# Attention heads in pairs, each with its own bank, and values that fill two column groups of TensorE

### What is the reference?

```python
logits = jnp.einsum('bqhd,bqkd->bqhk', qb, kg).astype(jnp.float32) * scale      # branch A, on the selected keys
p = jax.nn.softmax(logits, axis=-1)
return jnp.einsum('bqhk,bqkd->bqhd', p.astype(v.dtype), vg)
...
logits = jnp.einsum('bqhd,bkhd->bhqk', qb, k).astype(jnp.float32) * scale       # branch B
logits = jnp.where(causal[None, None], logits + decay, -jnp.inf)
p = jax.nn.softmax(logits, axis=-1)
return jnp.einsum('bhqk,bkhd->bqhd', p.astype(v.dtype), v)
```

### Which lines change?

Two heads, u = 0 and 1, form a pair p. Head u always uses bank u for its score and bank 2 + u for its transposes. TensorE's order in one iteration is score(p, 0), transposes(p-1, 0), score(p, 1), transposes(p-1, 1), values of pair p-2. A score waits until the exponential of the same bank's previous head is done. The queries lie once, without zero rows; a score contracts over the 64 rows of its head. The values become the stationary operand (64 columns) and the transposed probabilities move (128 columns); the two heads of a pair write partitions 0 to 63 and 64 to 127 of one bank, so the output comes out transposed. The division moves behind this: VectorE takes the reciprocal of the row sums, TensorE spreads them over partitions with six small products per six heads, ScalarE copies these to SBUF, and VectorE multiplies straight into `oT`. The three transposes and the ScalarE copy per six heads are gone, and so are the four clearing writes of GpSimd per layer. The removed loops of the three engines are those of the listing above and are left out here.

```diff
-        place["slot2_rest"] = (place["slot2"][0] + KEYS * 2, SLOT * 4 - KEYS * 2)
-        aq_odd = sb("aq_odd", [P, 3, NTOK], over="slot2_rest")
-        bq_odd = sb("bq_odd", [P, 3, NTOK], over="slot3")
-        aqP = [qk[:, 0:3 * NTOK].rearrange("p (b n) -> p b n", b=3), aq_odd]
+        aq = qk[:, 0:3 * NTOK].rearrange("p (b n) -> p b n", b=3)
         pooled = [qk[0:HD, 0:512], oTf[0:HD, 1024:1536]]
         poolw = qk[0:HD, 512:1024].rearrange("p (g d) -> p g d", g=4)
         hist = qk[0:HIST, 1024:1280]
         hTf = hT[:, :, :].rearrange("p k n -> p (k n)")
-        bqP = [hTf[:, 0:3 * NTOK].rearrange("p (b n) -> p b n", b=3), bq_odd]
+        bq = hTf[:, 0:3 * NTOK].rearrange("p (b n) -> p b n", b=3)
         bkT = hTf[:, 3 * NTOK:3 * NTOK + 3 * KEYS].rearrange("p (b n) -> p b n", b=3)
         akT = hTf[:, 3 * NTOK + 3 * KEYS:3 * NTOK + 4 * KEYS]
-        probs = [pp[:, 0, i, :] for i in range(2)]
-        probsT = [pp[:, 1, i, :] for i in range(2)]
+        probs = [[pp[:, i, u, :] for u in range(2)] for i in range(2)]
+        probsT = [[z[:, 0:4, c:c + P] for c in pair_at] for pair_at in ((AQ, AQ + P), (AQ + 2 * P, IQ))]
+        recip = slots[:, 3, 1024:1408].rearrange("p (q n) -> p q n", q=3)
         poolm = pp[:, :, :, :].rearrange("p a b n -> p (a b) n")
...
-                pool.memset(bqP[0][HD:P, :, :], 0.0).then_inc(q_clear, 1)
-                pool.memset(aqP[0][HD:P, :, :], 0.0).then_inc(q_clear, 1)
-                pool.memset(aqP[1][0:HD, :, :], 0.0).then_inc(q_clear, 1)
...
-                pool.memset(bqP[1][0:HD, :, :], 0.0).then_inc(q_clear, 1)
...
+                base, pbase, tbase = NATT * L, NPAIR * L, NTM * L
+
+                def score(p, u):
+
+                    t, m, h = items[2 * p]
+                    r, w = ROWS[t], KW[t]
+                    keys, head = slice(KCOL[t], KCOL[t] + w), slice(u * HD, (u + 1) * HD)
+                    if p:
+                        pe.wait_ge(p_ready, base + 2 * p - 1 + u)
+                    qT, kT = (aq[head, h // 2, tok(t)], akT[head, keys]) if m == 0 else (bq[head, h // 2, tok(t)], bkT[head, h // 2, keys])
+                    last = mm(ps[0:r, u, 0:w], qT, kT, start=True, stop=(m == 0))
+                    if p == 3 and u == 0:
+                        last.then_inc(block_begun, 1)
+                    if m:
+                        mm(ps[0:r, u, 0:w], sel[0:3 * 32, h + u:h + u + 1].to_broadcast([3 * 32, r]), negcum3[:, keys],
+                           start=False, stop=False)
+                        last = mm(ps[0:r, u, w - r:w], identb[0:r, 0:r], cmask[0:r, 0:r], start=False, stop=True)
+                    last.then_inc(s_ready, 1)
+
+                def turn(p, u):
+
+                    t, m, h = items[2 * p]
+                    r = ROWS[t]
+                    pe.wait_ge(p_ready, base + 2 * p + 1 + u)
+                    if p:
+                        pe.wait_ge(pt_evac, base + 2 * p - 1 + u)
+                    for b, (c0, kr, _) in enumerate(key_blocks(t)):
+                        last = nc.tensor.transpose(ps[0:kr, 2 + u, b * P:b * P + r], probs[p % 2][u][0:r, c0:c0 + kr], ident[0:r, 0:r])
+                    last.then_inc(pt_ready, 1)
+
+                def value_pair(p):
+
+                    t, m, h = items[2 * p]
+                    tm, r = p // 3, ROWS[t]
+                    pe.wait_ge(pt_evac, base + 2 * p + 2)
+                    if h == 0 and tm:
+                        pe.wait_ge(rs_evac, tbase + tm)
+                    blocks = key_blocks(t)
+                    for b, (_, kr, src) in enumerate(blocks):
+                        for u in range(2):
+                            if src == "past":
+                                v = past[:, HD:2 * HD] if m == 0 else past[:, 576 + (h + u) * HD:576 + (h + u + 1) * HD]
+                            else:
+                                c = AV if m == 0 else BV + (h + u) * HD
+                                v = z[0:kr, src, c:c + HD]
+                            last = mm(ps[u * HD:(u + 1) * HD, 4 + tm % 2, h // 2 * P:h // 2 * P + r], v,
+                                      probsT[p % 2][u][0:kr, b, 0:r], start=(b == 0), stop=(b == len(blocks) - 1))
+                    last.then_inc(pv_done, 1)
+
+                def spread_sums(tm):
+
+                    r = ROWS[items[tm * AH][0]]
+                    pe.wait_ge(rinv_ready, tbase + tm + 1)
+                    if tm:
+                        pe.wait_ge(ot_evac, tbase + tm)
+                    for h in range(AH):
+                        u, q = h % 2, h // 2
+                        last = mm(ps[u * HD:(u + 1) * HD, 4 + (tm + 1) % 2, q * P:q * P + r],
+                                  rinv[0:r, tm % 2, h:h + 1].to_broadcast([r, HD]), ident[0:r, 0:r], start=True, stop=True)
+                    last.then_inc(rs_ready, 1)
+
+                for p in range(NPAIR + 2):
+                    for u in range(2):
+                        if p < NPAIR:
+                            score(p, u)
+                        if 1 <= p <= NPAIR:
+                            turn(p - 1, u)
+                    if p >= 2:
+                        value_pair(p - 2)
+                    if p % 3 == 0 and p:
+                        spread_sums(p // 3 - 1)
...
                     if kind == "a":
-                        A(aqP[0][0:HD, :, tok(t)], src[0:HD, 0:3, :], ACT.Copy, scale=HD ** -0.5)
-                        A(aqP[1][HD:P, :, tok(t)], src[HD:P, 0:3, :], ACT.Copy, scale=HD ** -0.5)
+                        A(aq[:, :, tok(t)], src[:, 0:3, :], ACT.Copy, scale=HD ** -0.5)
                         A(akT[0:HD, keycol(t)], src[0:HD, 3, :], ACT.Copy)
                         A(akT[HD:P, keycol(t)], src[0:HD, 3, :], ACT.Copy).then_inc(at_evac_act, 1)
                     else:
                         A(bkT[:, :, keycol(t)], src[:, 0:3, :], ACT.Copy).then_inc(at_evac_act, 1)
 
+                base, tbase = NATT * L, NTM * L
+
+                def recip_copy(tm):
+
+                    r, bank = ROWS[items[tm * AH][0]], 4 + (tm + 1) % 2
+                    act.wait_ge(rs_ready, tbase + tm + 1)
+                    if tm:
+                        act.wait_ge(ot_evac, tbase + tm)
+                    A(recip[:, :, 0:r], ps[:, bank, 0:3 * P].rearrange("p (q n) -> p q n", q=3)[:, :, 0:r], ACT.Copy).then_inc(rs_evac, 1)
+
+                for p in range(NPAIR):
+                    t, m, h = items[2 * p]
+                    r, w, tm = ROWS[t], KW[t], p // 3
+                    if p % 3 == 1 and p > 1:
+                        recip_copy(tm - 1)
+                    if p >= 2:
+                        act.wait_ge(pt_ready, base + 2 * p - 2)
+                    for u in range(2):
+                        i = 2 * p + u
+                        act.wait_ge(mx_ready, base + i + 1)
+                        A(probs[p % 2][u][0:r, 0:w], ps[0:r, u, 0:w], ACT.Exp, bias=nmax[0:r, i % 12:i % 12 + 1],
+                          scale=1.0 if m else -1.0, accum_out=rsum[0:r, tm % 2, h + u:h + u + 1]).then_inc(p_ready, 1)
+                recip_copy(NTM - 1)
...
-                        for half, rows_ in enumerate((slice(0, HD), slice(HD, P))):
-                            last = V.tensor_scalar(bqP[half][rows_, :, tok(t)], src[rows_, 0:3, 0:ROWS[t]], HD ** -0.5, None, ALU.mult)
-                        last.then_inc(at_evac_dve, 1)
+                        V.tensor_scalar(bq[:, :, tok(t)], src[:, 0:3, 0:ROWS[t]], HD ** -0.5, None, ALU.mult).then_inc(at_evac_dve, 1)
 
                 for f in range(KD):
                     dve.wait_ge(b_ready, 24 * L + f + 1)
                     gate = gT[:, 2 * KD + f, :]
                     V.tensor_tensor(halves(gate), pair(f % 4), halves(gate), ALU.mult).then_inc(b_evac, 1)
 
+                base, pbase, tbase = NATT * L, NPAIR * L, NTM * L
+                for p in range(NPAIR + 2):
+                    if p < NPAIR:
+                        t, m, h = items[2 * p]
+                        r, w = ROWS[t], KW[t]
+                        for u in range(2):
+                            i = 2 * p + u
+                            dve.wait_ge(s_ready, base + i + 1)
+                            out, low = ps[0:r, u, 0:w], nmax[0:r, i % 12:i % 12 + 1]
+                            if m == 0:
+                                V.tensor_tensor_reduce(out, out, amask[0:r, MOFF[t]:MOFF[t] + w], -1.0, -LOWEST, ALU.add, ALU.min,
+                                                       accum_out=low).then_inc(mx_ready, 1)
+                            else:
+                                V.tensor_reduce(low, out, AX.X, ALU.max, negate=True).then_inc(mx_ready, 1)
+                    if p % 3 == 0 and p:
+                        tm = p // 3 - 1
+                        r = ROWS[items[tm * AH][0]]
+                        dve.wait_ge(p_ready, base + 2 * p)
+                        V.reciprocal(rinv[0:r, tm % 2, :], rsum[0:r, tm % 2, :]).then_inc(rinv_ready, 1)
+                    if 1 <= p <= NPAIR:
```

(76 more changed lines are left out.)

### What does the profiler show before the change?

One profiled execution on the slowest core, in us unless ns is written; L12 is line 12 of the kernel. 1 busy time (PEld: TensorE's weight loads), 2 busy tenths in 40 slices (PEclk: granted clock), 3 DMA queues, 4 the chain that ended last, 5 costly groups with the idle time before them and its releaser, 6 DMA issues.

```text
span 2169.6 us, 43856 instructions
## 1 busy us (share of the span) xinstructions
PE 2084.1 (96%) x17037; PEld 1835.1 (85%) x17037; DVE 1120.2 (52%) x2207; ACT 885.6 (41%) x1675; POOL 440.4 (20%) x280
## 2 busy tenths in 40 slices
PE   6999999999999999999999999999999999999994
PEld 5777999777999999999888999778978888888873
DVE  4043943555543333334145923655356767766778
ACT  5334322331242222223334322331267777777764
POOL 1333432000000000000334431000041333222352
PEclk8999999988999999999999999989999999999997
DMA  9774221602243233223553230002388888888882
GB/s 319 249 249 133 86 89 40 200 1 73 78 117 92 66 105 99 67 81 96 193 193 119 78 97 20 15 1 84 103 280 283 264 299 276 283 278 281 272 299 95
DMA packets 227502, 328.35 MB, mean 151 GB/s; under 512 B 7806, under 2 KB 150796, under 8 KB 226812
## 3 DMA queue, kind: packets, MB, share of 16 engines
q1 hardware_dynamic: 219072, 303.41, 42.8%
q0 software_dynamic: 5632, 18.41, 2.6%
q10 hardware_dynamic: 2668, 4.71, 0.6%
HBM read 310.29 MB, written 26.16 MB: 155 GB/s over the span
## 4 chain that ended last, share of the span: by engine, by line
PE 90%; DVE 4%; ACT 2%; issue 2%; DMA 2%; POOL 0%; ACTq 0%; DVEq 0%; SPq 0%; POOLq 0%
PE ps L1558 18%; PE ps L1171 16%; PE ps L1521 11%; PE ps L1112 10%; PE ps L1019 6%; PE ps L1543 5%; PE ps L1496 4%; PE ps L1332 3%; PE ps L1318 3%; PE ps L1041 2%; PE ps L1296 2%; PE ps L1480 2%; PE ps L1461 1%; PE ps L986 1%; PE ps L1099 1%
## 5 line engine op out<-in xcount | busy, mean ns | idle before, releaser
L1171 PE MATMUL ps<-hH,slotsR 128*128 128x272 f32 x1536 | 293.7, 291 | 2.3 <-ACT oT L1771 2.1
L1558 PE MATMUL ps<-hR,wR 128*128 128x272 f32 x2016 | 253.0, 288 | 1.8 <-DVE wR L2354 1.8
L1558 PEld LDWEIGHTS ps<-hR,wR 128*128 128x128 f32 x2016 | 252.7, 188 | 2.0 <-issue 2.0
L1171 PEld LDWEIGHTS ps<-hH,slotsR 128*128 128x128 f32 x1536 | 243.9, 190 | 3.2 <-issue 2.7
L1171 PE MATMUL ps<-hL,slotsR 128*128 128x272 f32 x768 | 223.0, 290 | 0.0
L2354 DVE TENSOR_TENSOR wR<-slots,wR 128x1024 fp32r<-128x1024 f32 (+1 forms) x76 | 82.4, 1085 | 245.9 <-ACT wR L1655 245.8
L1655 ACT ACTIVATE wR<-slots 128x1024 fp32r<-128x1024 f32 (+1 forms) x76 | 72.0, 948 | 282.7 <-PE ps L1558 279.4
L2494 DVE TENSOR_TENSOR w_moreR<-w_more,high 128x512 fp32r<-128x512 f32 x216 | 170.0, 848 | 25.2 <-ACT high L1875 14.3
L1875 ACT ACTIVATE high<-w_more 128x512 fp32r<-128x512 f32 x256 | 156.3, 633 | 49.1 <-PE ps L1521 25.3
L2494 DVE TENSOR_TENSOR slotsR<-slots,high 128x512 fp32r<-128x512 f32 (+1 forms) x208 | 131.0, 684 | 84.1 <-PE ps L1496 60.9
L1112 PE MATMUL ps<-slotsR,hH 128*128 128x250 f32 (+1 forms) x608 | 170.4, 280 | 0.0
(11 more groups left out here) (414 smaller groups left out, 4273.4 us busy)
## 6 DMA issues: line engine op xcount, KB each, us to landing
w_more<-in_moe_w_down SPq DMA_DIRECT2D x32, 1024.0 KB, 5.0
slots<-in_w_in SPq DMA_DIRECT2D x24, 1024.0 KB, 5.2
slots<-in_ada_w SPq DMA_DIRECT2D x19, 1024.0 KB, 7.2
slots<-in_w_in SPq DMA_DIRECT2D x18, 1000.0 KB, 6.7
slots<-in_moe_w_gate SPq DMA_DIRECT2D x16, 1024.0 KB, 5.7
slots<-in_moe_w_up SPq DMA_DIRECT2D x16, 1024.0 KB, 5.2
w_more<-in_moe_w_gate SPq DMA_DIRECT2D x16, 1024.0 KB, 5.3
w_more<-in_moe_w_up SPq DMA_DIRECT2D x16, 1024.0 KB, 5.4
```

What stands on the lines that cost most here:

```text
L1171: last = mm(ps[:, 2 * out_pair + a, 0:HALF], w[:, c], r[:, n], start=(k == i == 0), stop=(k == KD - 1 and i == 2))
L1558: last = mm(ps[:, 2 * out_pair + h, 0:HALF], wR[:, buf, a, k * P:(k + 1) * P], rhs(k, b)[:, c], start=(first and k == 0 and i == 0), stop= ...
```

### How long did it take before?

| what | us |
|---|---|
| median of 3 runs (lowest to highest) | 2166.49 (2165.08 to 2172.4) |
| span of the profiled execution | 2169.6 |
| TensorE busy | 2084.1 (96%) |
| VectorE busy | 1120.2 (52%) |
| ScalarE busy | 885.6 (41%) |
| GpSimd busy | 440.4 (20%) |
| value products (L1318), matmuls on full tiles, 480 | 75.4 |
| transposes of probabilities (L1296), full, 240 | 64.8 |
| attention of the first layer, first score to first product of the branches | 394.6 to 498.7 |

### Did it help?

Run time went up by 1.1%.

| | median, us | range | ratio to before, 95% interval |
|---|---|---|---|
| before | 2166.92 | 2165.08 to 2172.4 | |
| changed | 2193.89 | 2184.36 to 2196.67 | 1.0108 [1.0079, 1.0136] |

A forecast was written before the change was run, and what follows sets the result against it. The prediction took TensorE to bound the kernel where the change acts. Savings of 24 and 8 us, against 10 for spreading and 5 for waits, made 17 us less: 2150 us, range 2134 to 2178, faster with chance 0.64.

The forecast's parts named there:

- The score stays as it is, "about 0.9" us in tile 3: In a head's loop in tile 3, the score was taken at about 0.9 us, with no term for 64 rows.
- Two column groups of the value products run side by side: Value products: if a pair's two heads overlap, a block and head costs 0.11 instead of 0.21 us.
- That they gain 24 us: Value products: 240 full blocks and heads in two layers, each 0.11 instead of 0.21 us, save 24 us.
- Spreading the sums costs about 0.5 us per six heads: Division: twelve records, 0.65 us, replace 0.34 us of transposes; with the longer tail about 0.5 us, 20 times, 10 us.
- Two banks in place of three would hold in wide tiles and cost 5 us in small ones: Score banks: a head's 2.9 us loop fits 3.5 us of TensorE per pair in tile 3; small-tile waits cost 5 us.
- Less work in the small tiles might bring the fall of the clock forward: Sample tile, already at mean clock 0.65: less work can bring the fall forward; no size, left to the range.
- The strongest rival, column groups that do not overlap, 2181 us: Value products: no float32 overlap, no gain, spreading twice as dear, with waits some 15 us more; slower overall 0.22.
- the 8 of the small tiles: Sample tile and heads of small tiles, which now carry fewer waits: about 8 us less.
- The sum of the priced parts, 17 us less: Whole kernel: 32 us saved, minus 10 for spreading and 5 for small-tile waits, is 17 us less.

### Why was the prediction wrong?

The forecast was 2150 us, 2134 to 2178, and faster; the kernel took 2193.89 us.

The main cause of the measured outcome is a part of the change that the forecast gave no price: the scores now contract over 64 rows instead of 128, and each stands alone between the transposes and values, which use all 128 rows. With the zero-padded 128-row queries put back and all else as changed, the kernel took 2144.85 us, 49 us less; with only the 64-row scores put into the kernel before, it took 2205.43 us, 38 us more. Of the 49 us, by the traces, about a third is weight loads that are no longer taken ahead, and two thirds is TensorE's clock, which stands at half for 94 us of the two attentions instead of 24.

- **The score stays as it is, "about 0.9" us in tile 3: this is the step that failed.** The forecast gave the change from 128 to 64 rows no term. With 128 rows put back, the two attentions of the traced execution take 181.2 us instead of 229.1, so 47.9 less, in three pieces. First, at full clock a pair of tile 2, branch A, takes 3.65 us with 64 rows and 3.17 with 128, as the weight loads at each change between 64 and 128 rows start only with the product that needs them. Over tiles 2 and 1 that is 41.9 against 36.6 us per layer, and with 2 us per layer in tile 3 some 15 us in all. Second, the clock falls in the opening: with that gap alone filled the kernel took 2178.15 us, 15.7 us less, and tile 3 took 13.8 us less over both layers. Third, the sample tile and tile 0 take 39.9 and 40.5 us per layer against 30.1 and 31.2, some 19 us in all, with 64 us at half clock instead of 24.
- **Two column groups of the value products run side by side: right. That they gain 24 us: too much.** A value record with 128 moving columns takes 0.064 us when two column groups alternate (sixteen in 1.02 us), against 0.10 us before for the record with 64 columns from which the forecast was made. That they run side by side is what the Trainium skill, "TensorE: Matmul & The Clock Gate", Part 3, says of tiles in distinct column groups; the trace agrees, with sixteen records in 1.02 us. But the forecast let all 240 blocks of keys and head fall from 0.21 us, the price of records in a row, to 0.11. Between transposes a block had cost only 0.17 us, and after the change it costs 0.13, so a pair of heads gained 0.56 us in tile 3, where 0.8 was forecast, and 0.22 in tile 2, branch A, where 0.6 was. At each change to or from the 64-column products a weight load also lost its overlap, which cost the transposes before the values 0.10 us a pair in tile 3. With the 128-row queries put back, tiles 3, 2 and 1, at full clock there and in the kernel before, take 60.0 us per layer instead of 62.5, so 4.9 us less in all, where the forecast's terms for them (216 of the 240 blocks, 12 of the 20 spreadings) make 15.6.
- **Spreading the sums costs about 0.5 us per six heads: about right.** Twelve records take 0.75 us at full clock (0.65 forecast) and 1.43 us at half clock, in place of 0.34 us of transposes.
- **Two banks in place of three would hold in wide tiles and cost 5 us in small ones: right for the wide, not seen in the small.** Between the opening and the last values the records stand back to back in all tiles, and four banks changed little in the traced execution outside the opening. The forecast put a pair of tile 3 at 3.5 us of TensorE work; it took 4.77, which leaves the other engines more room. What was not foreseen is the opening: 1.65 us of idle time behind the first pair.
- **Less work in the small tiles might bring the fall of the clock forward: left to the range, and not what happened.** The time at half clock in the two attentions rose from 49 to 94 us with the 64-row scores. With the 128-row queries put back and the rest of the change in place it was 24 us, so the work saved did not bring the fall forward.
- **The strongest rival, column groups that do not overlap, 2181 us: 13 us from the measured time by luck, and wrong in kind.** The groups overlap. Its terms do not make its time either: nothing gained on the values, twice 10 us for the spreading and 5 for the waits are 25 us, or 17 with the 8 of the small tiles, not 15.

The sum of the priced parts, 17 us less, is near the 22 us by which the change without its 64-row scores is faster than the kernel before, but by luck. In the traces of the two the attentions differ by 24.5 us. About 13 us of that is the clock (24 us at half clock instead of 49), which the sum left out, while the values gained less than it held.

The Trainium skill, "TensorE: Matmul & The Clock Gate", Part 3, says in its list of what overlaps that weight loads overlap with running products only when the row group differs; just above, the same Part says that a load is also taken ahead when it goes to the background weight buffer. This case's trace differs from the first and fits the second: with 128 rows throughout, a load for the transposes started 0.32 us before its own product, while the score was running (419.04 against 419.36). Where the load went, no run shows. What took the overlap away was a change in the shape of the products, between 64 and 128 rows (load and product both at 427.34) or between 128 and 64 columns (both at 420.76 in the run with 128-row queries).

Not settled is what the clock reacts to. The traces show that with 64-row scores between products of 128 rows it falls sooner and stays down longer, and that the same gap of 1.65 us drops it with 64 rows and not with 128. When the two 64-row scores of a pair were issued side by side, some 31 us stood at half clock, near the 24 with 128 rows, so it is not 64-row products as such. Whether the rows left empty or the exposed loads do this was not told apart. With four score banks the five executions of one kernel took from 2169 us at a mean clock of 0.969 to 2188 us at 0.959, so the clock's part also differs from one execution to the next.

### What carries over to other kernels?

In these runs a score over half the rows took no less time than a zero-padded one over all rows (1.05 us against 0.87 to 0.96 at 512 columns); it paid only when another over the other half followed at once. Here two 64-row scores back to back took 1.06 us together, and that order with four banks gave 2114.34 us, while the same scores one by one between full-row products made the kernel slower. So price each switch of the rows or columns used, look at the starts of the weight loads against the products before them, and compare the time at half clock before and after: here it was two thirds of the loss. And take the price of a product from all the places where it stands, not from one run of six.

### What did the runs show that had not been expected?

- Two 64-row scores of 512 columns, on different rows and into different banks, run side by side: 1.13 us for four records.
- A weight load of 128 rows behind a 64-row product, and of 64 rows behind a 128-row one, is not taken ahead while that product runs: in tile 2 it starts with its own product, at 427.34 and 427.81. The same holds for the change to 64 columns and back (420.76 and 421.78 with the 128-row queries).
- A gap of 1.65 us on TensorE cost about 15 us through the clock with 64-row scores (2193.89 against 2178.15 us with the gap filled), and 2.4 us with 128-row scores (2147.28 against 2144.85), where the clock did not fall in tile 3.
